# Eight expert ids from the eight best keys of each half alone, and the first query's copy moved up

## The edit

For the first pair a new function, `first_ids`, takes the eight best keys of each half, forms their 64 sums, takes the eight best of these, and decodes them with tables of 8 by 8; it releases the first eight ids. `choose(0)` then leaves out what `first_ids` has done (the first eight keys, the best eight sums and their places), and does the rest as before. The other pairs are chosen as before; `decode` has the side of the table as an argument. On ScalarE the copy of the first query comes ahead of the second copy of h.

```diff
--- before.py
+++ after.py
@@ -603,9 +603,9 @@
                 act.activation(gate_exp[:, j * TOPK:(j + 1) * TOPK], best[:, :], ACT.Exp, bias=neg_best[:, j % 2:j % 2 + 1],
                                accum_out=gate_sum[:, 0, j:j + 1]).then_inc(gates_exp, 1)
 
+            query_copy(0)
             act.wait_ge(h2_ready, 1)
             act.activation(h2[:, :, 1, :], h2[:, :, 0, :], ACT.Copy).then_inc(h2_twice, 1)
-            query_copy(0)
             gates(0)
             query_copy(1)
 
@@ -890,14 +890,16 @@
 
                 s = lambda p: ps[:, 4, p * P:(p + 1) * P]
                 dve.wait_ge(key_scores, j + 1)
-                for p in range(2):
-                    steps.count(V.max(top_v[:, p, 0:8], s(p)))
-                steps.wait()
-                apart()
+                if j > 0:
+                    for p in range(2):
+                        steps.count(V.max(top_v[:, p, 0:8], s(p)))
+                    steps.wait()
+                    apart()
                 for p in range(2):
                     steps.count(V.match_replace(left[:, p, :], top_v[:, p, 0:8], s(p), REMOVED))
-                for p in range(2):
-                    steps.count(V.max_index(top_i[:, p, 0:8], top_v[:, p, 0:8], s(p)))
+                if j > 0:
+                    for p in range(2):
+                        steps.count(V.max_index(top_i[:, p, 0:8], top_v[:, p, 0:8], s(p)))
                 steps.wait()
                 apart()
                 for p in range(2):
@@ -909,6 +911,26 @@
                 steps.wait()
                 V.tensor_copy(top_f[:, :, :], top_i[:, :, :]).then_inc(level1_done, 1)
 
+            def first_ids():
+
+                s = lambda p: ps[:, 4, p * P:(p + 1) * P]
+                few = cand_left[:, 0:4, :].rearrange("p a b -> p (a b)")
+                dve.wait_ge(key_scores, 1)
+                for p in range(2):
+                    steps.count(V.max(top_v[:, p, 0:8], s(p)))
+                steps.wait()
+                apart()
+                for p in range(2):
+                    steps.count(V.max_index(top_i[:, p, 0:8], top_v[:, p, 0:8], s(p)))
+                square = [P, 8, 8]
+                steps.after(V.tensor_tensor(few.rearrange("p (a b) -> p a b", b=8), top_v[:, 0, 0:8].unsqueeze(2).to_broadcast(square),
+                                            top_v[:, 1, 0:8].unsqueeze(1).to_broadcast(square), ALU.add))
+                steps.after(V.max(best[:, 0:8], few))
+                apart()
+                steps.count(V.tensor_copy(top_f[:, :, 0:8], top_i[:, :, 0:8]))
+                steps.after(V.max_index(pos[:, 0, 0:8], best[:, 0:8], few))
+                decode(0, 0, EARLY, 8)
+
             def level2(j):
 
                 flat = lambda tile: tile[:, :, :].rearrange("p a b -> p (a b)")
@@ -917,31 +939,29 @@
                 square = [P, TOPK, TOPK]
                 steps.after(V.tensor_tensor(cand[:, :, :], top_v[:, 0, :].unsqueeze(2).to_broadcast(square),
                                             top_v[:, 1, :].unsqueeze(1).to_broadcast(square), ALU.add))
-                steps.after(V.max(best[:, 0:8], flat(cand)))
-                apart()
-                steps.count(V.max_index(pos[:, 0, 0:8], best[:, 0:8], flat(cand)))
-                if j == 0:
-
-                    steps.wait()
-                    decode(j, 0, EARLY)
+                if j > 0:
+                    steps.after(V.max(best[:, 0:8], flat(cand)))
+                    apart()
+                    steps.count(V.max_index(pos[:, 0, 0:8], best[:, 0:8], flat(cand)))
                 steps.count(V.match_replace(flat(cand_left), best[:, 0:8], flat(cand), REMOVED))
                 steps.wait()
                 steps.after(V.max(best[:, 8:16], flat(cand_left)))
                 V.tensor_scalar(neg_best[:, j % 2:j % 2 + 1], best[:, 0:1], -1.0, None, ALU.mult).then_inc(best_ready, 1)
                 steps.after(V.max_index(pos[:, 0, 8:16], best[:, 8:16], flat(cand_left)))
-                decode(j, EARLY if j == 0 else 0, TOPK)
-
-            def decode(j, a, b):
-
-                steps.count(V.tensor_scalar(pos[:, 1, a:b], pos[:, 0, a:b], 4, None, ALU.logical_shift_right))
-                steps.after(V.tensor_scalar(pos[:, 2, a:b], pos[:, 0, a:b], 15, None, ALU.bitwise_and))
+                decode(j, EARLY if j == 0 else 0, TOPK, TOPK)
+
+            def decode(j, a, b, side):
+
+                steps.count(V.tensor_scalar(pos[:, 1, a:b], pos[:, 0, a:b], side.bit_length() - 1, None, ALU.logical_shift_right))
+                steps.after(V.tensor_scalar(pos[:, 2, a:b], pos[:, 0, a:b], side - 1, None, ALU.bitwise_and))
                 steps.after(V.tensor_copy(pos_f[:, :, a:b], pos[:, 1:3, a:b]))
-                four = [P, 2, b - a, TOPK]
-                found, key = (match[:, i].rearrange("p (h k) a -> p h k a", h=2)[:, :, a:b, :] for i in range(2))
+                four = [P, 2, b - a, side]
+                found, key = (match[:, i].rearrange("p (h k) a -> p h k a", h=2)[:, :, a:b, 0:side] for i in range(2))
                 steps.after(V.tensor_tensor(found, pos_f[:, :, a:b].unsqueeze(3).to_broadcast(four),
-                                            iota[:, :].unsqueeze(1).unsqueeze(1).to_broadcast(four), ALU.is_equal))
-                dve.wait_ge(level1_done, j + 1)
-                steps.after(V.tensor_tensor(key, found, top_f[:, :, :].unsqueeze(2).to_broadcast(four), ALU.mult))
+                                            iota[:, 0:side].unsqueeze(1).unsqueeze(1).to_broadcast(four), ALU.is_equal))
+                if side == TOPK:
+                    dve.wait_ge(level1_done, j + 1)
+                steps.after(V.tensor_tensor(key, found, top_f[:, :, 0:side].unsqueeze(2).to_broadcast(four), ALU.mult))
                 steps.after(V.tensor_reduce(picked[:, :, a:b], key, X_AXIS, ALU.add))
                 V.scalar_tensor_tensor(ids[:, j * TOPK + a:j * TOPK + b], picked[:, 0, a:b], float(P), picked[:, 1, a:b],
                                        ALU.mult, ALU.add).then_inc(ids_ready, 1)
@@ -976,6 +996,7 @@
                 V.tensor_tensor(diag[:, g % DIAGS, 0:size, :], stacked[:, :].unsqueeze(1).to_broadcast(shape),
                                 weight[:, at].unsqueeze(2).to_broadcast(shape), ALU.mult).then_inc(diag_ready, 1)
 
+            first_ids()
             choose(0)
 
             dve.wait_ge(h2_rows, 1)
```

## The program it belongs to

```python
s = jnp.einsum('thpd,pnd->thpn', q, sub_keys.astype(jnp.float32))
sv, si = lax.top_k(s, PEER_TOPK)
cand = sv[..., 0, :, None] + sv[..., 1, None, :]
cand_id = si[..., 0, :, None] * PEER_N_KEYS + si[..., 1, None, :]
...
top_s, top_pos = lax.top_k(cand, PEER_TOPK)
ids = jnp.take_along_axis(cand_id, top_pos, axis=-1)
g = jax.nn.softmax(top_s, axis=-1)
...
u = peer_u[ids_c]
a = jax.nn.gelu(jnp.einsum('chkd,cd->chk', u, h_c).astype(jnp.float32))
w = (g_c * a).astype(h_c.dtype)
return jnp.einsum('chk,chkd->cd', w, peer_v[ids_c])
```

## Baseline

| what | before |
|---|---|
| time, median of 3 runs (lowest, highest) | 407.96 us (407.68, 409.71) |
| the profiled execution's own time | 407.91 us |
| its span, slowest core (6); all cores | 406.1 us; 399.6 to 406.1 us |
| busy: PE, DVE, ACT, POOL | 274.0, 233.6, 93.7, 69.8 us |
| HBM read, mean rate over the span | 120.57 MB, 298 GB/s |
| chain that ended last: DMA, PE, DVE | 46%, 30%, 14% |
| of it, transfers of gathered rows into `uv_rows` | 35% |
| the 64 gathers on the software queue | 67.36 MB |

### Its profile

How to read it: one execution, slowest core, us unless ns; L and a number is a source line. 1 busy time by engine, 2 the same in 40 slices (tenths; PEclk the granted TensorE clock), 3 DMA queues, 4 the chain that set the end, 5 groups by cost and what they waited for, 6 DMA issues and landing times.

```text
span 406.1 us, 4121 instructions; the slowest of 8 cores (399.6 to 406.1 us)
## 1 busy us (share of the span) xinstructions
PE 274.0 (67%) x1520; PEld 174.8 (43%) x1520; DVE 233.6 (58%) x549; ACT 93.7 (23%) x198; POOL 69.8 (17%) x96
## 2 busy tenths in 40 slices
PE   3192589999999999988794793246542266533553
PEld 1181149698799998448691361012110011101110
DVE  1379527857687426547343984596445955444453
ACT  4454217427314252212400300110001100000002
POOL 5300000000000000000723042232421333222000
PEclk9997588999899999999658696866867866676985
DMA  7988999999587996892799999999999999999980
GB/s 176 351 215 299 304 306 324 313 340 327 193 260 241 318 327 249 266 355 118 237 312 324 333 343 340 344 342 352 340 316 319 346 341 344 332 351 341 345 319 26
DMA packets 18646, 121.10 MB, mean 298 GB/s; under 512 B 2147, under 2 KB 2659, under 8 KB 5570
## 3 DMA queue, kind: packets, MB, share of 16 engines
q0 software_dynamic: 9360, 67.36, 48.6%
q1 hardware_dynamic: 8672, 53.03, 39.6%
q10 hardware_dynamic: 594, 0.44, 0.8%
HBM read 120.57 MB, written 0.26 MB: 298 GB/s over the span
## 4 chain that ended last, share of the span: by engine, by line
DMA 46%; PE 30%; DVE 14%; issue 4%; POOL 2%; ACT 2%; SPq 1%; POOLq 0%; DVEq 0%
DMA uv_rows<-in_peer_uv,ids 35%; DMA wq_fox<-in_w_q 6%; PE ps L1003 4%; PE ps L1004 4%; PE ps L1005 4%; PE ps L1285 4%; DVE uv_rows L964 3%; DMA xr<-in_x_in 3%; DVE a_raw L677 3%; POOL uv_rows L418 2%; DMA a_raw<-in_w_ada 2%; PE ps L1199 2%; PE ps L1061 2%; PE ps L1115 2%; PE ps L1138 2%
## 5 line engine op out<-in xcount | busy, mean ns | idle before, releaser
L1285 PE MATMUL ps<-uv_rows,diag 128*64 128x512 f32 x256 | 87.7, 843 | 91.7 <-DVE diag L976 91.7
L964 DVE CUSTOM_DVE_ANT_0 uv_rows<-uv_rows,ps 128x1024 f32<-128x1024 f32 x64 | 77.4, 1220 | 81.8 <-DMA uv_rows<-in_peer_uv,ids 81.7
L418 POOL DMA_INDIRECT uv_rows<-in_peer_uv,ids x64 | 60.7, 949 | 299.9 <-DVE ids L946 181.1
L1285 PEld LDWEIGHTS ps<-uv_rows,diag 128*64 128x64 f32 x256 | 23.1, 191 | 153.4 <-DVE diag L976 107.3
L677 DVE CUSTOM_DVE_ANT_0 a_raw<-a_raw,silu_row 128x1024 f32<-128x1024 f32 x44 | 51.7, 1218 | 4.2 <-DMA a_raw<-in_w_ada 4.2
L621 ACT ACTIVATE act_sb<-dots 128x4 f32<-128x4 f32 (+2 forms) x19 | 3.9, 205 | 168.2 <-DVE dots L964 168.2
L1245 PEld LDWEIGHTS ps<-h,w_pq 128*128 128x128 f32 x192 | 28.2, 239 | 1.6 <-issue 1.6
L1245 PE MATMUL ps<-h,w_pq 128*128 128x64 f32 x192 | 28.4, 323 | 0.0
L1003 PE MATMUL ps<-xt_hi,qw_hi 128*128 128x512 f32 (+3 forms) x64 | 21.3, 333 | 0.0
L1004 PE MATMUL ps<-xt_lo,qw_hi 128*128 128x512 f32 (+3 forms) x64 | 21.0, 328 | 0.0
L1005 PE MATMUL ps<-xt_hi,qw_lo 128*128 128x512 f32 (+3 forms) x64 | 20.8, 325 | 0.0
(11 more groups left out here) (250 smaller groups left out, 427.3 us busy)
## 6 DMA issues: line engine op xcount, KB each, us to landing
a_raw<-in_w_ada SPq DMA_DIRECT2D x22, 1024.0 KB, 14.6
w_pq<-in_w_pq SPq DMA_DIRECT2D x4, 2048.0 KB, 17.5
wo_sb<-in_w_o SPq DMA_DIRECT2D x4, 1024.0 KB, 12.5
xr<-in_x_in SPq DMA_DIRECT2D x4, 512.0 KB, 9.7
wq_diff<-in_w_q SPq DMA_DIRECT2D x2, 1024.0 KB, 12.4
wk_diff<-in_w_k SPq DMA_DIRECT2D x2, 1024.0 KB, 19.3
wq_fox<-in_w_q SPq DMA_DIRECT2D x2, 1024.0 KB, 24.2
wk_fox<-in_w_k SPq DMA_DIRECT2D x2, 1024.0 KB, 29.2
```

The source lines that it names most:

```text
L418: pool.indirect_dma_start(uv_rows[:, n % UV_SLOTS, :], None, peer_uv, bass.IndirectOffsetOnAxis(ap=ids[:, n:n + 1], axis=0)).then_inc(uv_l ...
L964: V.tensor_tensor_reduce(uv_rows[:, slot, 0:D], uv_rows[:, slot, 0:D], ps[:, 5:7, :].rearrange("p a n -> p (a n)"), 1.0, 0.0, ALU.mult, AL ...
L1285: done = mm(ps[half * OWN:(half + 1) * OWN, 0, :], diag[:, g % DIAGS, e, :], uv_rows[:, slot, D + half * HALF:D + (half + 1) * HALF], star ...
```

## Timing with the edit

The kernel now needs 0.92% less time.

| what | measured |
|---|---|
| time, median of 6 runs (lowest, highest) | 404.48 us (402.78, 405.86) |
| ratio to the kernel before, 95% interval | 0.9908 (0.9883 to 0.9933), 3.8 us or 0.9% faster |
| span of the slowest core (3), all cores | 402.3 us; 394.8 to 402.3 us |

The median of all six runs of the kernel before, 409.3 us, contains two disturbed executions (422.8 and 426.7 us), which the ratio leaves out.

A forecast was written before the change was run, and what follows sets the result against it. The prediction took the DMA transfers as the bound from the first gather on. Savings of 0.6, 1.6, 0.7, 0.45 and some 0.3 us summed to 3.6 us, reaching the end almost whole: 404.6 us, range 403.4 to 406.3 us.

The forecast's parts named there:

- The bound: From the first gather to the end, DMA transfers set the time: 0.98 busy at 340 GB/s over 240 to 395 us.
- The size of the lead: On the path to the first gather, shortened work sums to 3.6 us; that gather should issue near 188.8 us.
- The query's copy ahead of the copy of h: Before the first gather, the copy of h (0.63 us) leaves the path to the query's copy: about 0.6 us.
- The shorter way to the ids: VectorE before the gather: six operations behind the ids 1.6, sums 0.7, decoding 0.45, waits 0.3 us.
- An operation over 64 sums: On VectorE, three operations shrink from 256 sums to 64; estimated 0.2 us each instead of 0.43, gaining 0.7 us.
- The second eight ids: During the first eight gathers, these ids come about a microsecond earlier, well ahead of need; eight gathers take some ten microseconds to issue.
- The ring: From the first gathers, 11 slots of 1 MB at 340 GB/s last about 34 us, so the queue should not run dry.
- The step that missed: TensorE is in the third query until 212.5 us, so the first slots come free no earlier than before the change.

## Looking back

### Why the prediction was right, and where one step missed

It forecast 404.6 us and 404.48 us was measured. The main cause of the gain is the earlier first gather: against a vector operation that both kernels share, it issues 3.5 us earlier (mean of 8 cores, 11.32 to 7.85 us), and as the transfers of the gathered rows keep the DMA engines busy to the end (0.98 to 0.99 behind 240 us, in both kernels), the last of the 64 dot products comes 3.7 us earlier. Held back until the second eight ids were there, with all other work as early as in the changed kernel, the gathers started 13.70 us behind that operation, and the kernel took 1.0047 times the time of before (1.0027 to 1.0067): the gain was gone.

- The bound. The forecast took the transfers as the limit from the first gather on. The rate stayed (340 before, 339 GB/s after) and the end moved. Right.
- The size of the lead. 3.6 us were summed; 3.55 us were measured between the slowest cores of the two traces, 3.5 us on the mean. The query's copy ahead of the copy of h was put at 0.6 us; a kernel with that order alone issued its first gather 0.7 us earlier on four cores and 0.6 us on the mean. The shorter way to the ids was put at 3.05 us; a kernel with that part alone issued its first gather 2.9 us earlier on cores 0 to 3 (11.26 to 8.39 us). An operation over 64 sums was estimated at 0.2 us; the trace of after has 0.20 us for the addition and 0.23 us for the maximum. The Trainium skill, page "VectorE: DVE Perf Modes", section "The TRN2 errata", gives an fp32 addition of N elements (N + 151)/0.96 ns; as an estimate that is 224 ns for 64, 291 for 128 and 424 for 256. The trace agrees within 0.03 us (0.20 us for the addition over 64, 0.29 for a multiplication over 128, 0.42 for the addition over 256).
- The second eight ids. About a microsecond earlier was forecast; it was 1.3 us, well ahead of the ninth gather, the first that needs them.
- The ring. It was said that 11 slots last about 34 us. The end was compared with the first refill (the twelfth gather, the first that needs a freed slot) over the cores of two kernels, one with the ids' part of the change alone and one with the third query's matmuls done twice. Refills up to 31 us behind the first gather cost nothing that stands out from the spread of the cores (3.7 us); from 37.2 to 48.8 us each microsecond cost one, on a line that begins at some 34 us (14.4 us lost at 48.8 us). Right, and the size too.
- The step that missed: that TensorE is in the third query until 212.5 us and the first slots come free no earlier than before the change. The forecast took this for a schedule that stays where it was. It did not. On cores 4 to 7 the first matmul on gathered rows even comes a little earlier against the shared operation (27.1 to 32.2 us; before, on all cores, 30.8 to 32.8 us). On cores 0 to 3, one die, it comes later, at 33.3 to 42.9 us: the count that TensorE raises behind the second query's matmuls rises 2.7 to 9.1 us late there, and TensorE stands still that long. In the changed kernel the first gather is issued 4.3 to 7.1 us ahead of that query's last matmul, before the change it was 1.5 to 3.1 us. Measured from the first gather, the first matmul on gathered rows comes up to 34.7 us later, where it was 19.6 to 21.1 us; on that core the first refill comes at 37.0 us, beyond what the ring covers. The end moved less there: the last dot product is 3.9 us earlier on cores 4 to 7 (214.5 to 210.6 us) and 3.5 us earlier on cores 0 to 3 (215.0 to 211.5 us), where the core with the refill at 37.0 us gained 1.6 us only (215.3 to 213.7 us).

So the time was met with a slack that was far smaller than thought, and that it was met so closely is partly luck. The changed kernel run again beside the kernel before on another chip gained 0.5% only (0.9952, 0.9933 to 0.9971). There the late count was on cores 4 to 7, the die that had the slowest core already, and the trace shows the DMA engines idle for 2.3 us on one of them, between 226 and 229 us. In the first comparison it was on cores 0 to 3, which had more room: in the one execution of the kernel before with its cores on record their slowest took 403.5 us, that of cores 4 to 7 406.1 us; over the six runs of the changed kernel the means are 402.6 and 401.2 us. This fits, but how much of the difference between the two comparisons is due to it was not separated.

Why the count is late stays open. Shown is this: it was late on four cores, all of one die, in all five traces in which the gathers start within 9 us of the shared operation, sometimes on the first and sometimes on the second die. It was on time (0.05 us) in the kernel before and with the gathers held back, and with only the copies' order changed, where gathers start in between, 0.6 and 0.7 us late on two cores. It is no matter of ScalarE: with the copy moved to VectorE, ScalarE went on at once and VectorE waited 3.2 to 10.8 us instead, and the count's own record in the trace is late too (203.59 us on one core, where the last matmul's recorded end is 194.47 us). The records set the last matmul ahead of the wait, but on this the Trainium skill, page "Perfetto Trace Analysis", section "Summary: the profiler window per engine type", says that the end of a TensorE operation in a profile is an estimated one. No run here shows whether the matmul itself or only its signal was late. That the traffic of the gathers does it is suggested by the kernel that held them back, and not more.

### What to carry to other kernels

Where a long phase is bound by transfers to its very end, an operation on the way to its first transfer can cost its full time: 3.5 us cut there brought the last dot product 3.7 us forward and the kernel's time 3.8 us down, though on another chip 2.0 us only. A first batch needs only what it needs: the eight best sums can only come from the eight best of each half, and the rest of the choice can run in the shadow of the gathers. When the start of such a phase is moved, work out how long its buffers last and hold that against the moment when the next engine frees one, on each core; here the buffers lasted 34 us and the first freed one was refilled some 22.5 us behind the first gather, a margin of 11.5 us, and it was gone on some cores (36.9 to 37.2 us) after a change that touched neither.

### What the runs showed of the hardware that was not expected

The count that TensorE raises behind its second query came 2.7 to 11.2 us later than its last recorded matmul on all four cores of one die and on none of the other, in each of the five traces in which the first gather was issued well before that query's end (4.3 us or more in each). The die changed between kernels (cores 0 to 3 in one, 4 to 7 in four). Where the lead was 3.1 us or less, the count came within 0.06 us, but for two cores with 0.5 and 0.7 us. Two engines that waited for it, ScalarE and VectorE, took it up within 0.1 us of its rise.
